# One matmul of 512 moving columns for the products of the high weights with both halves of the activations

## The chip, the cores and the metric

The kernel runs on one core of a Trainium2 chip. The metric is the device time of one launch in microseconds, the median of several runs. Profiles are of one execution, taken by the hardware profiler; the engines are TensorE (PE, its weight loads PEld), VectorE (DVE), ScalarE (ACT), GpSimd (POOL) and SyncE (SP).

## What is computed

Two transformer blocks on 256 tokens of width 2048, in float32. The first has two layers, each with 16 heads (6 of neighbourhood attention, 6 of dilated attention with rotary positions, 4 over a memory). The second has one layer: a state-space mixer beside differential attention, two gated projections, and a feed-forward part of width 11 x 512 = 5632.

```python
def first_block(x, mem, norm_g, w_in, na_rpb, mem_norm_g, w_mem_kv, w_out, final_g):
    for l in range(DEPTH):                       # 2
        h = rms_norm(x, norm_g[l])
        z = h @ w_in[l]
        ...
        mk, mv = jnp.split(mem_n @ w_mem_kv[l], 2, axis=-1)
        ...
        y = jnp.concatenate([o_na * jax.nn.silu(na_g), o_dl * jax.nn.silu(dl_g), o_m * jax.nn.silu(m_g)], axis=-1)
        x = x + y @ w_out[l]
    return rms_norm(x, final_g)

def second_block(x, ...):
        z = h @ w_in[l]
        y_ssm = s5_mixer(z[..., :o_q], ...)      # ends in y * sigmoid(y @ w_glu + b_glu)
        y_attn = diff_attention(...)
        m = (jax.nn.sigmoid(z[..., o_gs:o_ga]) * (y_ssm @ w_proj_ssm[l])
             + jax.nn.sigmoid(z[..., o_ga:]) * (y_attn @ w_proj_attn[l]))
        x = x + m @ w_out[l]
        h = rms_norm_2(x, norm2_w[l], RMS_EPS)
        x = x + (jax.nn.silu(h @ w_ffn_gate[l]) * (h @ w_ffn_up[l])) @ w_ffn_down[l]
```

## The kernel before

**Split products.** All large products run in the type fp32r, with both operands split into an upper and a lower part: w = w_hi + w_lo, x = x_hi + x_lo, and the product is w_hi x_hi + w_hi x_lo + w_lo x_hi, summed in PSUM. Activations lie with the feature on the partition: `x_hi`, `x_lo`, `m_hi`, `m_lo`, `y_hi`, `y_lo` are 16 blocks of 128 x 256 (tokens) each.

**The stream of weights.** The weights come as chunks of 128 x 1024, 8 blocks of 128 x 128, through a ring of `RING` = 4 slots. SyncE loads a chunk into `w_raw`; ScalarE rounds it to `w_hi` (line 729, in the feed-forward part 1190) once the load has landed and TensorE has released the slot's last chunk (`w_free`); VectorE subtracts to get `w_lo` (1350 and 1965); TensorE uses both. Each engine's instructions run in the order in which they are written.

**Jobs.** Most of the program is 65 periods of four jobs; a job is two chunks. `chunk` (2066) issues for each block three products of 256 columns (2075 to 2077) into the first half of a bank `z_ps`; the second half is mostly unused. A job's result is emptied by VectorE: `evac` (1371) and `evac2` (1625) multiply it by the reciprocal norm, `evac_rope` (1376) applies the rotary factors, `evac_gate` (1819) is for the gates, `evac_u` (1629) for the state-space input, `out_block` (1432) and `x3_block` (1939) add it to the residual, `mix` (1926) takes two banks' halves at once. `z_free` counts emptied jobs, and a job waits for the one four (in the heads) or two jobs (gates, projections) back. The heads' softmax, the state-space scan and the gates' activation functions run between the jobs; VectorE's order in a head, for instance, alternates two splits with a piece of attention work and one emptying. The gated unit (`P_GLU`) has jobs of another form, two results in one bank.

**The feed-forward part.** 11 groups of four hidden blocks. A group's 16 chunks of gate and up weights go through `ffn_chunk` (2409), where the activations are stationary and 512 columns of weights move (2426, 2427, 2432). Then come 8 chunks of the down product of the group ahead (`down`, 2446): chunk n of a group is number n = 2k + s, it gives two blocks b of 128 x 256, and each of them is the sum of 4 blocks of weights with three products each (2459 to 2461). VectorE adds the results to the residual `res` in `ffn_down` (1995). The four banks are s_ps, v_ps (k even) and p_ps, o_ps (k odd), one for each chunk, with b choosing the half. `down_used` counts the pairs k that were emptied.

VectorE's order around it (`ffn_group`, 2030) is, for q = 9, 10, 11: the two splits of chunks 2q+2 and 2q+3 of the group, then the emptying of pair k = q - 9, so chunks 16 + 2k and 17 + 2k. In the last group the order is the same, with the splits one pair further ahead.

```python
    if not (isinstance(g, int) and g == 0 and k < 2):
        pe.wait_ge(down_used, 4 * g + k - 1)
    ...
    for q in range(12):
        if q < 11:
            ffn_split(g, q + 1)
        ...
        if q >= 9:
            ffn_down(ffn_base(g) + 16, g - 1, q - 9)
```

## Time and profile before

| | |
|---|---|
| median of 3 runs | 2481.77 us (2481.74 to 2483.03) |
| span of the profiled execution | 2480.0 us, from first to last instruction |
| PE / PEld busy | 2440.9 / 2325.0 us |
| DVE / ACT / POOL busy | 1689.3 / 1223.0 / 623.0 us |
| granted TensorE clock, mean | 0.999 of full speed |
| DMA | 485 MB, 196 GB/s |

The profiled execution has no time of its own but its span, which is 1.8 us under the median of the runs. "Busy" is the union of the instructions' times; matmuls are pipelined, so their lengths overlap and their rate is seen in the distance between their starts. In a row of the trace, "line engine operation, output<-inputs, shape" is followed by the count; what stands in brackets at the end is the idle time of the engine just ahead and what ended it. The stages are: first block, layer 1 to about 555 us and layer 2 to 1090; attention, state space and gates of the second block to about 1515; gated unit and projections to 1735; feed-forward part to the end.

### The profile page before, as it was taken

How to read it: one execution, taken by the hardware profiler on the slowest of the kernel's cores; microseconds unless marked ns; L12 is line 12 of the kernel's file. 1: busy time of each engine (PE TensorE's matmuls, PEld its weight loads, DVE VectorE, ACT ScalarE, POOL GpSimd, SP SyncE). 2: the span in 40 equal slices, each digit the busy share in tenths (PEclk: the TensorE clock that was granted, in tenths of full speed). 3: DMA queues.
4: the chain of work that ended last, by engine and by line, in shares of the span. 5: the costliest groups of instructions: out<-in, count | busy, mean ns of one | idle time of the engine just before them, and what ended most of it. 6: DMA issues, size and time to landing. Idle time of an engine off the chain costs nothing.

```text
span 2480.0 us, 50498 instructions
## 1 busy us (share of the span) xinstructions
PE 2440.9 (98%) x18064; PEld 2325.0 (94%) x18064; DVE 1689.3 (68%) x2557; ACT 1223.0 (49%) x1818; POOL 623.0 (25%) x1007
## 2 busy tenths in 40 slices
PE   7999999999999999999999999999999999999999
PEld 7999999999999999999999999999888888888888
DVE  7876676668887777678878875665555555555555
ACT  5444444455566565566665444444444344444443
POOL 3310031257988995210012221111000000000000
PEclk9999999999999999999999999999999999999999
DMA  6765566556556655556466866765766766677764
GB/s 230 232 192 194 183 208 209 183 181 205 188 187 202 199 190 178 178 168 208 162 194 226 271 218 212 221 199 182 199 187 190 187 187 187 186 190 186 186 186 154
DMA packets 225485, 485.10 MB, mean 196 GB/s; under 512 B 22792, under 2 KB 130004, under 8 KB 225120
## 3 DMA queue, kind: packets, MB, share of 16 engines
q1 hardware_dynamic: 182912, 415.29, 54.8%
q10 hardware_dynamic: 31168, 35.66, 4.4%
q0 software_dynamic: 11296, 32.68, 4.3%
q8 instruction: 70, 1.15, 0.2%
q14 instruction: 39, 0.32, 0.0%
HBM read 455.20 MB, written 31.08 MB: 196 GB/s over the span
## 4 chain that ended last, share of the span: by engine, by line
PE 79%; DVE 8%; issue 4%; DMA 4%; ACT 3%; POOL 1%; ACTq 1%; DVEq 0%; POOLq 0%
PE z_ps L2075 15%; PE z_ps L2077 15%; PE z_ps L2076 15%; PE z_ps L2426 6%; PE z_ps L2427 6%; PE z_ps L2432 6%; DVE w_lo L1350 3%; ACT w_hi L729 1%; DMA arena<-na_pad_d 1%; PE o_ps L2114 1%; DMA na_bias_d<-arena 1%; PE o_ps L2461 1%; PE o_ps L2460 1%; PE o_ps L2459 1%; PE v_ps L2461 1%
## 5 line engine op out<-in xcount | busy, mean ns | idle before, releaser
L2075 PE MATMUL z_ps<-x_hi,w_hi 128*128 128x256 f32 x2816 | 814.8, 289 | 17.3 <-DVE w_lo L1343 10.4
L1350 DVE TENSOR_TENSOR w_lo<-w_raw,w_hi 128x1024 fp32r<-128x1024 f32 x520 | 637.4, 1253 | 262.8 <-ACT w_hi L729 261.0
L2077 PE MATMUL z_ps<-x_hi,w_lo 128*128 128x256 f32 x2816 | 798.5, 284 | 0.0
L2076 PE MATMUL z_ps<-x_lo,w_hi 128*128 128x256 f32 x2816 | 798.3, 283 | 0.0
L729 ACT ACTIVATE w_hi<-w_raw 128x1024 fp32r<-128x1024 f32 x520 | 533.9, 1052 | 282.9 <-PE z_ps L2077 241.2
L2075 PEld LDWEIGHTS z_ps<-x_hi,w_hi 128*128 128x128 f32 x2816 | 541.5, 192 | 24.1 <-issue 19.7
L2076 PEld LDWEIGHTS z_ps<-x_lo,w_hi 128*128 128x128 f32 x2816 | 541.7, 192 | 1.2
L2077 PEld LDWEIGHTS z_ps<-x_hi,w_lo 128*128 128x128 f32 x2816 | 541.4, 192 | 0.0
L1965 DVE TENSOR_TENSOR w_lo<-w_raw,w_hi 128x1024 fp32r<-128x1024 f32 x262 | 320.7, 1225 | 314.0 <-ACT w_hi L1190 314.0
L1190 ACT ACTIVATE w_hi<-w_raw 128x1024 fp32r<-128x1024 f32 x262 | 277.7, 1060 | 427.1 <-PE z_ps L2432 269.5
L2426 PE MATMUL z_ps<-w_hi,x_hi 128*128 128x512 f32 x704 | 275.0, 391 | 0.0
L2427 PE MATMUL z_ps<-w_hi,x_lo 128*128 128x512 f32 x704 | 274.2, 389 | 0.0
L2075 PE MATMUL z_ps<-y_hi,w_hi 128*128 128x256 f32 x768 | 219.5, 286 | 1.7 <-DVE y_lo L1922 1.0
L2076 PE MATMUL z_ps<-y_lo,w_hi 128*128 128x256 f32 x768 | 217.3, 283 | 0.0
L2077 PE MATMUL z_ps<-y_hi,w_lo 128*128 128x256 f32 x768 | 217.2, 283 | 0.0
L2432 PE MATMUL z_ps<-w_lo,x_hi 128*128 128x512 f32 x704 | 188.2, 389 | 0.0
L2075 PE MATMUL z_ps<-m_hi,w_hi 128*128 128x256 f32 x576 | 166.4, 289 | 4.4 <-DVE m_lo L1849 2.5
L2076 PE MATMUL z_ps<-m_lo,w_hi 128*128 128x256 f32 x576 | 163.7, 284 | 0.0
L2077 PE MATMUL z_ps<-m_hi,w_lo 128*128 128x256 f32 x576 | 163.6, 284 | 0.0
L2432 PEld LDWEIGHTS z_ps<-w_lo,x_hi 128*128 128x128 f32 x704 | 132.2, 188 | 27.5
L2427 PEld LDWEIGHTS z_ps<-w_hi,x_lo 128*128 128x128 f32 x704 | 132.3, 188 | 26.9
L2426 PEld LDWEIGHTS z_ps<-w_hi,x_hi 128*128 128x128 f32 x704 | 132.2, 188 | 26.8
(405 smaller groups left out, 4118.5 us busy)
## 6 DMA issues: line engine op xcount, KB each, us to landing
w_raw<-in_w SPq DMA_DIRECT2D x704, 512.0 KB, 4.3
w_raw<-in_w SPq DMA_DIRECT2D x80, 384.0 KB, 4.9
w_raw<-in_w SPq DMA_DIRECT2D x80, 128.0 KB, 2.9
tab_d<-arena ACTq DMA_DIRECT2D x32, 256.0 KB, 4.0
res<-tab_d POOLq DMA_DIRECT2D x16, 384.0 KB, 5.9
arena<-tab_d POOLq DMA_DIRECT2D x16, 384.0 KB, 6.1
tab_d<-arena ACTq DMA_DIRECT2D x32, 128.0 KB, 2.6
sg_d<-arena ACTq DMA_DIRECT2D x32, 128.0 KB, 5.1
```

The costliest lines, as they stand in the source:

```text
L729: act.activation(w_hi[:, n % RING, :], w_raw[:, n % RING, :], ACT.Copy).then_inc(w_hi_ready, 1)
L1190: act.activation(w_hi[:, k % RING, :], w_raw[:, k % RING, :], ACT.Copy).then_inc(w_hi_ready, 1)
L1350: dve.tensor_tensor(w_lo[:, n % RING, :], w_raw[:, n % RING, :], w_hi[:, n % RING, :].bitcast(F32), ALU.subtract).then_inc(w_lo_ready, 1)
L1965: dve.tensor_tensor(w_lo[:, k % RING, :], w_raw[:, k % RING, :], w_hi[:, k % RING, :].bitcast(F32), ALU.subtract).then_inc(w_lo_ready, 1)
L2075: pe.matmul(z, wh, hi[:, kt, :], start=(first and i == 0), stop=False)
L2076: pe.matmul(z, wh, lo[:, kt, :], start=False, stop=False)
L2077: m = pe.matmul(z, wl, hi[:, kt, :], start=False, stop=(last and i == len(kts) - 1))
L2114: m = pe.matmul(o_ps[:, 0, :], v_tok[:, k, :], probs_t[:, k, :], start=(k == 0), stop=(k == NQ - 1))
L2426: pe.matmul(z[t], x_hi[:, kt, r], hi_w[:, :, i * P:(i + 1) * P], start=(kt == 0), stop=False)
L2427: pe.matmul(z[t], x_lo[:, kt, r], hi_w[:, :, i * P:(i + 1) * P], start=False, stop=False)
L2432: m = pe.matmul(z[t], x_hi[:, kt, t * P:(t + 1) * P], lo_w[:, :, i * P:(i + 1) * P], start=False, stop=(kt == KT - 1))
L2461: m = pe.matmul(z, wl, y_hi[:, at + kt, :], start=False, stop=(kt == F_GROUP - 1))
```

## The change

The halves `x_hi` and `x_lo` (and m, y) become slices of one tensor `x_both`. In `chunk` and `down`, the products of w_hi with both are one matmul of 512 columns, into the two halves of a bank; w_lo x_hi is added into the first half. Emptying adds the halves: where the result was multiplied or rotated, a reduction over the two halves comes first, and the old operation works on its result; where it was added to the residual, a second addition follows. A new semaphore `z_added` orders the two. In the down product, each block b now fills a bank, so a chunk fills two of the four; the wait and its counts are by chunk. The gated unit keeps its three products. The starting semaphores for `ones` and `ident` become one.

```diff
-        x_hi = sb("x_hi", [P, KT, T], F32R)
-        x_lo = sb("x_lo", [P, KT, T], F32R)
...
+        x_both = sb("x_both", [P, 2, KT, T], F32R)
+        x_hi, x_lo = x_both[:, 0], x_both[:, 1]
...
+        z_banks = ctx.enter_context(nc.psum_tensor("z_ps", [P, 4, 2, T], F32))
+        a_banks = ctx.enter_context(nc.psum_tensor("a_ps", [P, 4, 2, T], F32))
+        z_ps = [z_banks[:, i] for i in range(4)]
+        s_ps, v_ps, p_ps, o_ps = (a_banks[:, i] for i in range(4))
...
+            def halves_sum(dst, z, p, c):
+
+                job_done(p, c)
+                dve.tensor_reduce(dst, z.rearrange("p a t -> p t a"), AX_X, ALU.add).then_inc(z_added, 1)
+                dve.wait_ge(z_added, added(p, c))
+
             def evac(dst, p, c, scale):
-                job_done(p, c)
-                dve.tensor_tensor(dst, z_ps[c % 4][:, 0, :], scale, ALU.mult).then_inc(z_free, 1)
+                halves_sum(dst, z_ps[c % 4], p, c)
+                dve.tensor_tensor(dst, dst, scale, ALU.mult).then_inc(z_free, 1)
...
             def out_block(p, c, l, n):
                 job_done(p, c)
-                dve.tensor_tensor(res[:, n, :], z_ps[c % 4][:, 0, :], res[:, n, :], ALU.add).then_inc(z_free, 1)
+                dve.tensor_tensor(res[:, n, :], z_ps[c % 4][:, 0, :], res[:, n, :], ALU.add).then_inc(z_added, 1)
+                dve.wait_ge(z_added, added(p, c))
+                dve.tensor_tensor(res[:, n, :], z_ps[c % 4][:, 1, :], res[:, n, :], ALU.add).then_inc(z_free, 1)
...
-                dve.tensor_tensor(pz, z_ps[c % 2][:], sg_in[c % 2], ALU.mult).then_inc(z_free, 1)
+                pair = z_banks[:, 2 * (c % 2):2 * (c % 2) + 2]
+                dve.tensor_reduce(pz, pair.rearrange("p s a t -> p s t a"), AX_X, ALU.add).then_inc(z_added, 1)
+                dve.wait_ge(z_added, added(p - 1, c))
+                dve.tensor_tensor(pz, pz, sg_in[c % 2], ALU.mult).then_inc(z_free, 1)
...
             def ffn_down(base, g, k):
 
-                dve.wait_ge(w_free, RING + base + 2 * k + 2)
-                dve.tensor_tensor(res[:, 4 * k:4 * k + 2, :], d_ps[k % 2][0][:], res[:, 4 * k:4 * k + 2, :], ALU.add)
-                dve.tensor_tensor(res[:, 4 * k + 2:4 * k + 4, :], d_ps[k % 2][1][:], res[:, 4 * k + 2:4 * k + 4, :],
-                                  ALU.add).then_inc(down_used, 1)
+                for s in range(2):
+                    pair, r = a_banks[:, 2 * s:2 * s + 2], slice(4 * k + 2 * s, 4 * k + 2 * s + 2)
+                    dve.wait_ge(w_free, RING + base + 2 * k + s + 1)
+                    dve.tensor_tensor(res[:, r, :], pair[:, :, 0, :], res[:, r, :], ALU.add).then_inc(z_added, 1)
+                    dve.wait_ge(z_added, added(P_FFN - 1, 0) + 8 * g + 2 * k + s)
+                    dve.tensor_tensor(res[:, r, :], pair[:, :, 1, :], res[:, r, :], ALU.add).then_inc(down_used, 1)
...
-            def chunk(z, p, n, kts, hi, lo, first, last, wait_kt=None):
+            def chunk(z, p, n, kts, both, first, last, wait_kt=None):
...
-                    pe.matmul(z, wh, hi[:, kt, :], start=(first and i == 0), stop=False)
-                    pe.matmul(z, wh, lo[:, kt, :], start=False, stop=False)
-                    m = pe.matmul(z, wl, hi[:, kt, :], start=False, stop=(last and i == len(kts) - 1))
+                    pe.matmul(z, wh, both[:, :, kt, :], start=(first and i == 0), stop=False)
+                    m = pe.matmul(z[:, 0, :], wl, both[:, 0, kt, :], start=False, stop=(last and i == len(kts) - 1))
...
             def down(base, g, k, at):
 
-                if not (isinstance(g, int) and g == 0 and k < 2):
-                    pe.wait_ge(down_used, 4 * g + k - 1)
                 pe.wait_ge(fg_lo, 2 * g + 2)
                 for s in range(2):
                     n = 2 * k + s
+                    if not (isinstance(g, int) and g == 0 and k == 0):
+                        pe.wait_ge(down_used, 8 * g + n - 1)
                     pe.wait_ge(w_lo_ready, base + n + 1)
                     for b in range(2):
-                        z = d_ps[k % 2][s][:, b, :]
+                        z = a_banks[:, 2 * s + b]
                         for kt in range(F_GROUP):
                             c = (F_GROUP * b + kt) * P
                             wh, wl = w_hi[:, n % RING, c:c + P], w_lo[:, n % RING, c:c + P]
-                            pe.matmul(z, wh, y_hi[:, at + kt, :], start=(kt == 0), stop=False)
-                            pe.matmul(z, wh, y_lo[:, at + kt, :], start=False, stop=False)
-                            m = pe.matmul(z, wl, y_hi[:, at + kt, :], start=False, stop=(kt == F_GROUP - 1))
+                            pe.matmul(z, wh, y_both[:, :, at + kt, :], start=(kt == 0), stop=False)
+                            m = pe.matmul(z[:, 0, :], wl, y_hi[:, at + kt, :], start=False, stop=(kt == F_GROUP - 1))
                     m.then_inc(w_free, 1)
```

The other emptyings (`evac_rope`, `evac2`, `evac_u`, `evac_gate`, `x3_block`) change in the same way, and the callers pass `x_both`, `m_both` or `y_both`.

TensorE's order in the down product, in the loop over the groups, from the end of chunk 1 to the start of chunk 2 (p_ps, o_ps, v_ps are banks; a row of REGISTER_ALU works out a wait's count); before:

```order
L2459 MATMUL v_ps<-y_hi,w_hi 128x256
L2460 MATMUL v_ps<-y_lo,w_hi 128x256
L2461 MATMUL v_ps<-y_hi,w_lo 128x256
L2449 REGISTER_ALU
L2453 REGISTER_ALU [waits fg_lo,down_used]
L2459 MATMUL p_ps<-y_hi,w_hi 128x256 [waits w_lo_ready]
L2460 MATMUL p_ps<-y_lo,w_hi 128x256
```

and now, at the same place (a_ps holds the four banks):

```order
L2481 MATMUL a_ps<-y_both,w_hi 128x512
L2482 MATMUL a_ps<-y_both,w_lo 128x256
L2474 REGISTER_ALU [waits fg_lo]
L2475 REGISTER_ALU [waits down_used]
L2481 MATMUL a_ps<-y_both,w_hi 128x512 [waits w_lo_ready]
L2482 MATMUL a_ps<-y_both,w_lo 128x256
```

Two instructions stand where three stood; the wait for `down_used` is here as before, with the count of the diff, and one more like it stands ahead of each odd chunk.

VectorE's order at the same place (q = 9 in the loop), the two splits and the emptying of the first pair; before:

```order
L1965 TENSOR_TENSOR w_lo<-w_raw,w_hi 128x1024 [waits w_hi_ready]
L1964 REGISTER_ALU
L1965 TENSOR_TENSOR w_lo<-w_raw,w_hi 128x1024 [waits w_hi_ready]
L1998 TENSOR_TENSOR res<-s_ps,res 128x512 [waits w_free]
L1999 TENSOR_TENSOR res<-v_ps,res 128x512
```

and now:

```order
L1979 TENSOR_TENSOR w_lo<-w_raw,w_hi 128x1024 [waits w_hi_ready]
L1978 REGISTER_ALU
L1979 TENSOR_TENSOR w_lo<-w_raw,w_hi 128x1024 [waits w_hi_ready]
L2014 TENSOR_TENSOR res<-a_ps,res 128x512 [waits w_free]
L2015 ISA
L2016 TENSOR_TENSOR res<-a_ps,res 128x512 [waits z_added]
L2014 TENSOR_TENSOR res<-a_ps,res 128x512 [waits w_free]
L2015 REGISTER_ALU
L2016 TENSOR_TENSOR res<-a_ps,res 128x512 [waits z_added]
```

The additions are four instead of two, each second one waits for the one ahead of it, and they stand behind the two splits as they did.

## Rows read from the trace of the kernel before

**Rows 1.** The page's first part: busy time, share of the span, instructions.
```profile
PE 2440.9 (98%) x18064; PEld 2325.0 (94%) x18064; DVE 1689.3 (68%) x2557; ACT 1223.0 (49%) x1818; POOL 623.0 (25%) x1007
```
**Rows 2.** Order of time, PE, products of 256 columns: start us, length us, instruction.
```profile
300.10 0.28 PE L2077 MATMUL z_ps<-x_hi,w_lo 128*128 128x256 f32 x1
300.22 0.28 PE L2075 MATMUL z_ps<-x_hi,w_hi 128*128 128x256 f32 x1
300.34 0.28 PE L2076 MATMUL z_ps<-x_lo,w_hi 128*128 128x256 f32 x1
```
**Rows 3.** The same view, products of 512 columns in the feed-forward part.
```profile
1807.49 0.39 PE L2426 MATMUL z_ps<-w_hi,x_hi 128*128 128x512 f32 x1
...
1808.17 0.39 PE L2427 MATMUL z_ps<-w_hi,x_lo 128*128 128x512 f32 x1
```
**Rows 4.** Busy us of each engine by stretch: stretch, length, engines, clock, DMA, GB/s.
```profile
560.00:980.00 420.00, 417.55 (x3341) 407.27 (x3340) 333.77 (x636) 255.33 (x507) 360.58 (x607) 1.00 0.60 196
1100.00:1500.00 400.00, 398.77 (x3274) 387.42 (x3270) 323.24 (x599) 219.27 (x327) 65.41 (x122) 1.00 0.65 212
...
1740.00:2480.00 740.00, 735.62 (x4285) 653.35 (x4283) 412.58 (x419) 299.57 (x305) 0.00 (x0) 1.00 0.68 186
```
**Rows 5.** PE's waits: us in total, times, longest.
```profile
PE z_ps L2075 <- DVE w_lo L1350: 8.2, 5, 2.8
PE p_ps L2105 <- DVE arena L1421: 5.3, 4, 2.3
...
PE z_ps L2140 <- DVE arena L1384: 2.2, 4, 0.6
```
**Rows 6.** Groups by line and shape, DVE: busy us, mean ns of one, idle before.
```profile
L1374 DVE TENSOR_TENSOR arena<-z_ps,rstd 128x256 f32<-128x256 f32 x88 | 36.5, 415 | 0.2
...
L1414 DVE TENSOR_REDUCE cols<-arena 128x2 f32<-128x512 f32 x32 | 22.0, 686 | 1.1
...
L1632 DVE TENSOR_TENSOR arena<-z_ps,rstd 128x256 f32<-128x256 f32 x8 | 4.9, 611 | 0.0
```
**Rows 7.** Order of time, PE, from down chunk 1 to chunk 2 of a group.
```profile
1894.22 0.28 PE L2461 MATMUL v_ps<-y_hi,w_lo 128*128 128x256 f32 x1
1894.34 0.28 PE L2459 MATMUL p_ps<-y_hi,w_hi 128*128 128x256 f32 x1
```
**Rows 8.** The same, ACT.
```profile
1894.54 1.06 ACT L1190 ACTIVATE w_hi<-w_raw 128x1024 fp32r<-128x1024 f32 x1 [1.82 <-PE v_ps L2461]
```
**Rows 9.** The same, DVE.
```profile
1895.63 1.23 DVE L1965 TENSOR_TENSOR w_lo<-w_raw,w_hi 128x1024 fp32r<-128x1024 f32 x1 [1.65 <-ACT w_hi L1190]
1896.77 0.68 DVE L1998 TENSOR_TENSOR res<-s_ps,res 128x512 f32<-128x512 f32 x1
1897.37 0.68 DVE L1999 TENSOR_TENSOR res<-v_ps,res 128x512 f32<-128x512 f32 x1
```
**Rows 10.** Order of time, a transpose on PE that waits for a DVE scale.
```profile
60.01 0.62 DVE L1421 TENSOR_SCALAR arena<-arena,cols 128x256 f32<-128x256 f32 x2
...
60.68 0.55 PE L2105 MATMUL p_ps<-ident,arena 128*128 128x128 f32 x3 [1.31 <-DVE arena L1421]
```
**Rows 11.** Order of time, PE, the products behind its longest gaps (in brackets).
```profile
344.67 0.55 PE L2105 MATMUL p_ps<-ident,arena 128*128 128x128 f32 x3 [2.27 <-DVE arena L1421]
...
557.64 0.36 PE L2075 MATMUL z_ps<-x_hi,w_hi 128*128 128x256 f32 x1 [2.82 <-DVE w_lo L1350]
...
1522.77 0.38 PE L2075 MATMUL z_ps<-m_hi,w_hi 128*128 128x256 f32 x1 [2.45 <-DVE m_lo L1849]
...
1534.01 0.36 PE L2075 MATMUL z_ps<-m_hi,w_hi 128*128 128x256 f32 x1 [2.00 <-DVE w_lo L1350]
```
**Rows 12.** Stretches behind those gaps, columns as in rows 4.
```profile
559.00:562.50 3.50, 3.50 (x19) 3.50 (x18) 1.80 (x6) 1.78 (x2) 1.45 (x5) 0.51 0.88 286
562.50:566.00 3.50, 3.50 (x28) 3.40 (x28) 3.30 (x8) 2.85 (x5) 3.28 (x6) 1.00 0.66 243
1535.00:1539.00 4.00, 4.00 (x23) 4.00 (x22) 3.02 (x5) 2.52 (x3) 0.00 (x0) 0.57 0.80 262
...
346.00:350.00 4.00, 4.00 (x36) 4.00 (x35) 2.16 (x4) 1.06 (x1) 0.52 (x1) 1.00 0.84 284
```

More of the change, by code:

```diff
@@ L2150, in head_period @@
                 mem = kind == "mem"
-                job(p, 0, m_hi if mem else x_hi, m_lo if mem else x_lo,
+                job(p, 0, m_both if mem else x_both,
                     (lambda kt: pe.wait_ge(x_lo_ready, l * KT + kt + 1)) if norm else None)
@@ L2159, in head_period @@
                     reach(pe, m_ready, 2 * h)
-                job(p, 1, m_hi if mem else x_hi, m_lo if mem else x_lo)
+                job(p, 1, m_both if mem else x_both)
                 if norm and l == 1:
@@ L2163, in head_period @@
                     column_sums(p_ps[:, 0, :], sq_sum[:, 0, :], sums_ready)
-                job(p, 2, x_hi, x_lo)
+                job(p, 2, x_both)
                 if norm and l == 0:
@@ L2305, in head_2 @@
                 p = P_QKV + i
-                job2(p, 0, x_hi, x_lo, (lambda kt: pe.wait_ge(x_lo_ready, DEPTH * KT + kt + 1)) if sums else None, 4)
+                job2(p, 0, x_both, (lambda kt: pe.wait_ge(x_lo_ready, DEPTH * KT + kt + 1)) if sums else None, 4)
                 if sums:
@@ L2312, in head_2 @@
                     values2(i)
-                job2(p, 1, x_hi, x_lo, ring=4)
+                job2(p, 1, x_both, ring=4)
                 if prev:
@@ L2317, in head_2 @@
                     output_sums(i)
-                job2(p, 2, x_hi, x_lo, ring=4)
-                job2(p, 3, x_hi, x_lo, ring=4)
+                job2(p, 2, x_both, ring=4)
+                job2(p, 3, x_both, ring=4)
                 pe.wait_ge(qk_sq_ready, i + 1)
@@ L2362, in gates @@
                 for c in range(4):
-                    job2(p, c, x_hi, x_lo)
+                    job2(p, c, x_both)
                     if attn is not None:
@@ L2387, in _ @@
                 for s in range(2):
-                    chunk(z_ps[c % 2][:, s, :], P_GLU, 2 * c + s, range(CH), m_hi, m_lo, True, True,
-                          (lambda kt: pe.wait_ge(yg_lo, kt + 1)) if c == 0 and s == 0 else None).then_inc(w_free, 1)
+                    z, n = z_ps[c % 2][:, s, :], 2 * c + s
+                    pe.wait_ge(w_lo_ready, 8 * P_GLU + n + 1)
+                    for kt in range(CH):
+                        if n == 0:
+                            pe.wait_ge(yg_lo, kt + 1)
+                        wh, wl = (w[:, n % RING, kt * P:(kt + 1) * P] for w in (w_hi, w_lo))
+                        pe.matmul(z, wh, m_hi[:, kt, :], start=(kt == 0), stop=False)
+                        pe.matmul(z, wh, m_lo[:, kt, :], start=False, stop=False)
+                        m = pe.matmul(z, wl, m_hi[:, kt, :], start=False, stop=(kt == CH - 1))
+                    m.then_inc(w_free, 1)
             pe.wait_ge(yo_lo, N_DH)
@@ L2480, in ffn_group @@
                         if not first:
-                            pe.wait_ge(down_used, 4 * (g - 1))
+                            pe.wait_ge(down_used, 8 * (g - 1))
                         turn_act(g - 1, turn_ps)
```

103 lines of the change are left out of this document (50 added, 53 removed).

## The prediction

> **What bounds the kernel now.** I read the page first: TensorE's matmuls are busy for 2440.9 of 2480.0 us, 98% [rows 1]. So the time is what TensorE takes for its matmuls plus a few waits, and VectorE and ScalarE count only where they make it wait. Next came the order of time on TensorE. A busy length of 0.28 us says little, since matmuls overlap; the distance from one start to the next is the price. A product of 256 moving columns starts 0.12 us after the one ahead, whichever operand changes [rows 2]. One of 512 columns takes 0.227 us (0.68 us for three) [rows 3]. 256 columns at 2.4 GHz are 106.7 ns and 512 are 213.3, so both sizes carry the same fixed 13.3 ns.
>
> The third view is the busy time by stretch. VectorE is busy for 334 of 420 us in layer 2 of the first block, 323 of 400 us in the attention and gate part of the second, and 413 of 740 us in the feed-forward part [rows 4]. It has room everywhere, but little in the first two. The list of TensorE's waits shows where it is late already: 5 times a weight split, 4 times a softmax scale, 4 times a rotary result [rows 5].
>
> **The saving.** Per 128 x 128 block of weights, three products of 256 columns (3 x 0.12 = 0.36 us) become one of 512 and one of 256 (0.2267 + 0.12 = 0.3467 us). It is one fixed cost, 13.3 ns, since the columns stay 768. The blocks are 520 chunks x 8, less the 8 x 8 of the gated unit that keep their form: 4096; and 11 groups x 8 chunks x 8 of the down product: 704. Together 4800 x 13.3 ns = **64.0 us less**, all of it on the engine that sets the end.
> The Trainium skill (TensorE: Matmul & The Clock Gate, section "Back-to-back issue gap") gives N/2.4 plus 2.5 ns for warm matmuls, by which the pair saves only 2.5 ns and the sum would have 12 us here. The rows disagree, 13.3 ns at both sizes, and I go by them.
>
> **The emptying.** Each result now lies in two halves of a bank. In 192 places (128 in the heads of the first block, 32 in the second block's heads, 32 gates) a reduce of 512 inputs comes ahead of the old multiplication, which waits for it. No row shows such a reduce from a bank with its inputs a half apart. The nearest is the reduce over 512 in SBUF, 0.686 us; an operation on 256 whose pattern is strided took 0.611 against 0.415 us, which for 512 inputs would add 0.39 [rows 6]. So 0.69 to 1.08 us; I take 0.69, the row with the same operation and as many inputs, and 0.04 for the wait between the two: 0.73 us. In all that is 192 x 0.73 = 140 us; the 16 mixed blocks (twice as wide, about 1.3 us each, estimated from 0.686) and 48 residual blocks with a second addition (0.45) make it about 182 us of VectorE work ahead of the feed-forward part.
> Is it hidden? Layer 2: 16 heads x 4 x 0.73 = 47 us of 86 free, and TensorE is 16 x 0.85 = 14 us quicker: 61 of 86. Second block's part: about 60 x 0.73 = 44, and 13: 57 of 77. So VectorE does not become the bound; splits run up to four ring slots ahead and take most of it. What is exposed are the 13 places of [rows 5], which have no slack: each stands behind a chain with one or two of the new reduces, so up to 1.46 us, **19 us more**. Below, nothing; above, all 182.
>
> **The down product: a new wait.** This is the step that decides. Before, a pair of chunks k fills two of four banks and waits for pair k-2 (`down_used`, 4g+k-1). Now a chunk n needs two whole banks, four banks hold two chunks, and it waits for chunk n-2 (8g+n-1). VectorE's order stays: two splits, and only then the emptying. The second of these splits is for chunk n+3 of the ring, whose slot is that of chunk n-1 (RING is 4), so ScalarE may start its upper part only when TensorE has finished chunk n-1. Thus chunk n, for n = 2, 4, 6, starts after: end of chunk n-1, upper part, lower part, two additions, in a row.
> The trace has every link of it. The last product of a second chunk starts at 1894.22 and the next chunk's first at 1894.34 [rows 7]. ScalarE starts the upper part at 1894.54 for 1.06 us [rows 8]; VectorE the lower part at 1895.63, and the first addition at 1896.77 for 0.68 us [rows 9]. The second addition now waits for the first: 1896.77 + 0.68 + 0.04 + 0.68 = 1898.17. TensorE starts 0.05 us after what it waits for (scale ends at 60.63, transpose at 60.68) [rows 10]. So the chunk starts at 1898.23 instead of 1894.34: 3.89 us late. Nothing else is queued on TensorE that could fill it: the wait stands ahead of the chunk in its order, and the upper parts behind it wait on ScalarE for that chunk, so the delay is not won back. It comes 3 times in each of 10 groups, and once more at the last group's first chunk, which follows the 10th group's directly: 31. Within the last group the splits are ahead by a pair and the emptying fits. **31 x 3.89 = 120.6 us more.** The first addition could run ahead of the splits, but does not.
>
> **The clock.** A gap of 3.7 us appears 31 times in dense work. After gaps of 2.82 and 2.00 us (at 557.64 and 1534.01, the second behind another of 2.45) the clock fell; after 2.27 us it did not [rows 11]. In the stretch after 557.64 it was granted at 0.51 (1.2 GHz mostly) with 19 products in 3.5 us, then 1.00 (2.4 GHz) with 28; behind 1534.01 it was 0.57; in the stretch after the gap of 2.27 us it stayed 1.00 [rows 12]. A gap of 3.7 us is longer than any that the clock fell after, so I let it fall each time. A fall costs 9 of 28 products' time, 1.1 us: **31 x 1.1 = 34 us more**; from 0, if it holds, to 1.75 (half of 3.5 us) each, 54 us.
> The Trainium skill (TensorE: Matmul & The Clock Gate, section "HAM oscillation — how this bites in real kernels") says that a loop of matmul bursts with waits between pays the fall in every round, and it speaks against this change: by it the 34 us are due, without it the sum is 2558. The rows after 557.64 agree with it.
>
> **The sum.** 2480.0 - 64.0 + 120.6 + 34.1 + 19 = 2589.7 us of span. The shown median of the runs is 2481.8, 1.8 above the profiled span, so I predict **2592 us**. The renamed tensors and the merged start semaphores cost nothing: they set the same addresses and one wait. Queues of SyncE and GpSimd issue the same transfers; the loads follow the lower parts, which go a chunk at a time as before.
>
> **Rivals.**
> - *The clock holds.* The gaps are followed by 5.5 us of dense work, and gaps of 2.27 us did nothing. Then 2592 - 34 = 2558. Against it: the fall after 2.82 us.
> - *The emptying is dear.* If the reduce takes 1.08 us, 75 us are added to VectorE; layer 2 then needs 61 + 25 = 86 of 86 free us, so that any unevenness reaches TensorE. With half of the added 75 exposed: about 2630.
> - *The weight loads were the fixed cost (faster).* If the 13.3 ns are spent because a load of weights needs as long as 256 columns, the second product hides behind the first's 213 ns and a block falls to its 320 ns of columns: 40 ns x 4800 = 192 us saved instead of 64, and 2592 - 128 = 2464. The point of balance is at 13.3 + 110/4800, or 36 ns saved a block. Against it: a product of 512 columns, with twice the time for the next load, shows the same 13.3 ns.
> - *The fixed cost is paid per piece.* The 512 columns of x_hi and x_lo lie in two places of SBUF. If each piece of 256 pays its 13.3 ns, nothing is saved: 2592 + 64 = 2656. Against it: a feed-forward product's 512 columns come in four pieces of 128 and take 0.227 us [rows 3].
>
> **Chances.** The forecast, stalls with the clock falling mostly: 0.58, 2570 to 2615. The clock holds: 0.22. Dear emptying: 0.10. The faster rival: 0.03. The cost per piece: 0.03. The rest, 0.04, is what I do not see, one quarter of it on the fast side. The range is to hold 8 in 10: the forecast's and the clock's cases and half of the dear one, 2545 to 2630. Faster or slower means by over 0.2%, some 5 us, which is about what this measurement can tell: faster 0.04, same 0.01, slower 0.95.
>
> **What would show it.** Right: starts of 0.227 and 0.12 us in turn on TensorE's order; in each down group three gaps of 3.7 us put down to VectorE's second addition; falls of the granted clock there; the first 1740 us shorter by some 35 us, the feed-forward part longer by some 145. Wrong: gaps in the down part much shorter than 3.7 us or fewer than 31; a reduce far from 0.69 us; weight splits waited for throughout layer 2, not in a few places; a product pair that is not 0.347 us.

## The result and the profile after

The changed kernel takes **2716.74 us** (median of 4 runs, 2711.78 to 2717.76), beside 2481.76 us of the kernel before on the same chip: 1.0943 times as long, 95% interval 1.0928 to 1.0958. That is 235 us longer where I forecast 110 longer, and above the range. The profiled execution has a span of 2716.0 us.

The page's first part and two of its groups, busy us and idle us before the group:

```profile
PE 2495.1 (92%) x13264; PEld 2123.6 (78%) x13264; DVE 1924.5 (71%) x2901; ACT 1216.9 (45%) x1818; POOL 630.7 (23%) x1007
...
L2481 PE MATMUL a_ps<-y_both,w_hi 128*128 128x512 f32 x704 | 305.6, 465 | 117.2 <-DVE res L2016 91.4
```

TensorE was busy for 98% of the span [rows 1] and is now for 92%. The group of the down product (line 2481) holds 117.2 us of idle time.

The stretches of the part ahead of the feed-forward part, and of the feed-forward part (length, busy us of PE, PEld, DVE, ACT, POOL, clock, DMA share, GB/s):

```profile
17.00:1793.00 1776.00, 1687.19 (x9628) 1450.40 (x9628) 1436.85 (x2370) 901.57 (x1487) 627.45 (x996) 0.98 0.61 192
1793.00:2716.00 923.00, 801.28 (x3618) 667.74 (x3616) 478.86 (x514) 304.45 (x311) 0.80 (x1) 0.93 0.57 150
```

The same cut lies at 1731 us in the kernel before, whose first part is this:

```profile
17.00:1731.00 1714.00, 1689.67 (x13705) 1657.39 (x13704) 1261.86 (x2115) 907.75 (x1487) 619.79 (x996) 1.00 0.62 199
```

So the first part is 62 us longer (I forecast 36 shorter) and the feed-forward part takes 923 us where it took 749, 174 longer (I forecast 145). TensorE stands idle for 89 us of the first stretch (24 before), VectorE is busy for 175 us more there, and the clock was at 0.93 of full speed in the second.

TensorE's waits of the whole span (us in total, times, longest), to be read beside [rows 5]:

```profile
PE a_ps L2481 <- DVE res L2016: 91.4, 24, 3.8
PE a_ps L2481 <- issue: 25.8, 7, 3.8
PE a_ps L2120 <- DVE arena L1428: 24.3, 11, 4.3
PE z_ps L2091 <- DVE w_lo L1348: 18.7, 27, 4.7
...
PE a_ps L2284 <- DVE arena L1678: 10.1, 8, 1.6
PE z_ps L2155 <- DVE arena L1391: 6.9, 4, 1.9
PE a_ps L2294 <- DVE arena L1667: 5.7, 5, 1.2
PE z_ps L2091 <- DVEq L1838: 5.0, 3, 2.2
```

The first two rows are the down product: 24 + 7 = 31 waits, as many as were forecast, thirty of 3.8 us and one of 2.97, the 28th (at 2652.80, in the down product of the tenth group). Below them stand the softmax scale (L1428; 5.3 us in 4 waits before), the weight splits (L1348; 8.2 in 5), and waits for VectorE that were hardly there (L1678 and L1667 in the heads of the second block, L1838 in the gates) or were shorter (the rotary result, L1391: 2.2 us in 4 waits of up to 0.6 before [rows 5], now 6.9 in 4 of up to 1.9).

The prices of the new work on VectorE (busy us, mean ns, idle before), beside [rows 6]:

```profile
L1377 DVE TENSOR_REDUCE arena<-z_ps 128x256 f32<-128x512 f32 x184 | 125.1, 680 | 0.6
L2016 DVE TENSOR_TENSOR res<-a_ps,res 128x512 f32<-128x512 f32 x88 | 60.8, 691 | 3.0
L2014 DVE TENSOR_TENSOR res<-a_ps,res 128x512 f32<-128x512 f32 x88 | 60.0, 682 | 10.1 <-PE a_ps L2482 10.1
```

The reduce takes 0.680 us, with 0.69 forecast; it was not dear. The order of time on TensorE in the last output product (start, length):

```profile
1759.71 0.39 PE L2091 MATMUL z_ps<-m_both,w_hi 128*128 128x512 f32 x1
1759.94 0.28 PE L2092 MATMUL z_ps<-m_both,w_lo 128*128 128x256 f32 x1
1760.05 0.39 PE L2091 MATMUL z_ps<-m_both,w_hi 128*128 128x512 f32 x1
```

512 columns, then 256: the starts lie 0.23 and 0.11 us apart. A period of 64 blocks takes 22.2 us there, 0.347 a block, against 23.0 before: in this stage the saving a block is the forecast one. It is less elsewhere. Over the blocks ahead of the feed-forward part whose next one starts within 0.375 us (3645 of 4096), the mean distance is 0.3505 us, so some 9.5 ns are saved a block and not 13.3.

**One stall of the down product.** VectorE, and TensorE behind it:

```profile
1889.10 1.23 DVE L1979 TENSOR_TENSOR w_lo<-w_raw,w_hi 128x1024 fp32r<-128x1024 f32 x1 [1.60 <-ACT w_hi L1188]
1890.24 0.68 DVE L2014 TENSOR_TENSOR res<-a_ps,res 128x512 f32<-128x512 f32 x1
1890.96 0.69 DVE L2016 TENSOR_TENSOR res<-a_ps,res 128x512 f32<-128x512 f32 x1
```

```profile
1887.70 0.28 PE L2482 MATMUL a_ps<-y_both,w_lo 128*128 128x256 f32 x1
1891.75 0.47 PE L2481 MATMUL a_ps<-y_both,w_hi 128*128 128x512 f32 x1 [3.78 <-issue]
```

TensorE finishes the first pair of chunks; VectorE waits 1.60 us for ScalarE's upper part, splits, adds, adds again, and only then TensorE goes on, 3.78 us later. This is the chain of [rows 7 to 9] with the two additions at its end. The stretches behind it show the clock (columns as above):

```profile
1891.75:1893.20 1.45, 1.45 (x8) 1.28 (x9) 1.18 (x2) 0.00 (x0) 0.00 (x0) 1.00 0.80 194
1893.20:1896.60 3.40, 3.40 (x13) 2.92 (x12) 0.00 (x0) 0.60 (x1) 0.00 (x0) 0.50 0.30 89
1896.60:1899.10 2.50, 2.50 (x15) 1.94 (x13) 1.22 (x1) 0.46 (x1) 0.00 (x0) 0.99 0.00 0
```

After the gap it is granted at 1.00, then at 0.50 (1.2 GHz) for 3.4 us, then at full speed again.

**Where the first part lost.** The table gives the time between the starts of the same weight splits on VectorE (line 1350 before, 1348 in the change; a period is 8 chunks of weights, and its third chunk is the mark). The last two columns belong to runs that are told of below.

| stretch (periods) | before, us | change | one half | some + squares |
|---|---|---|---|---|
| first four heads, layer 1 (0 to 4) | 98.6 | +14.1 | +0.3 | +0.1 |
| other heads, layer 1 (4 to 16) | 309.2 | -2.3 | -5.7 | -2.1 |
| output, layer 1 (16 to 20) | 108.5 | +0.3 | -2.1 | +0.3 |
| first heads, layer 2 (20 to 27) | 193.0 | +16.4 | +0.1 | -0.1 |
| other heads, layer 2 (27 to 36) | 247.3 | +0.1 | -4.7 | -0.4 |
| output, layer 2, and the second block's first head (36 to 41) | 128.1 | +9.6 | -0.5 | -2.9 |
| other heads, second block (41 to 48) | 192.0 | +17.4 | +0.6 | -0.1 |
| gates with attention (48 to 52) | 113.3 | +8.7 | -0.9 | +0.1 |
| other gates, gated unit (52 to 57) | 142.8 | -7.0 | -7.2 | -4.3 |
| projection (57 to 61) | 92.8 | +8.3 | -1.7 | 0.0 |
| last output, to the end of the part | 87.4 | -3.8 | -1.5 | -1.1 |
| sum | 1713.0 | +61.8 | -23.3 | -10.5 |

The loss is not spread evenly: six stretches lose 8 to 17 us each, the others gain or stay. The six are no places with one late wait. In the heads of the second block every period but the first is 2.4 to 3.4 us longer, most of them 2.6, which one period shows, before and now:

```profile
1210.19:1237.82 27.63, 27.55 (x222) 26.09 (x222) 22.97 (x36) 17.77 (x29) 2.06 (x4) 1.00 0.49 161
```

```profile
1257.09:1287.33 30.24, 27.30 (x157) 22.52 (x157) 25.63 (x41) 17.66 (x29) 2.07 (x4) 1.00 0.49 146
```

In the kernel before the same period took 27.63 us with VectorE busy for 22.97, so idle for 4.66. Now it takes 30.24 with 25.63 busy, idle for 4.61. VectorE's idle time hardly shrank; the 2.66 us of added work lengthened the period by 2.61. The idle time there is not room; the longest pieces of it are waits in VectorE's own order, for ScalarE:

```profile
1264.18 0.69 DVE L1658 SCALAR_TENSOR_TENSOR arena<-arena 128x512 f32<-128x512 f32 x1 [2.31 <-ACT arena L998]
...
1287.33 1.23 DVE L1348 TENSOR_TENSOR w_lo<-w_raw,w_hi 128x1024 fp32r<-128x1024 f32 x1 [1.54 <-ACT w_hi L727]
```

### The profile page after: what moved, and what is told of

Its sections match the earlier page's. It is cut to its first block, busy times and chain, and to the rows that moved or that the text cites. A ratio compares the mean times of both kernels' runs of the same rounds, so it can differ in the third digit from the quotient of the medians.

```text
span 2716.0 us, 41581 instructions
## 1 busy us (share of the span) xinstructions
PE 2495.1 (92%) x13264; PEld 2123.6 (78%) x13264; DVE 1924.5 (71%) x2901; ACT 1216.9 (45%) x1818; POOL 630.7 (23%) x1007
## 4 chain that ended last, share of the span: by engine, by line
PE 54%; DVE 22%; POOL 8%; issue 8%; ACT 6%; ACTq 1%; DMA 1%; DVEq 0%; POOLq 0%; SPq 0%
PE z_ps L2091 14%; DVE w_lo L1348 8%; PE a_ps L2481 8%; PE z_ps L2092 7%; PE z_ps L2448 6%; PE z_ps L2449 6%; PE z_ps L2454 6%; PE a_ps L2482 4%; ACT w_hi L727 3%; POOL arena L574 3%; POOL arena L571 2%; POOL arena L570 2%; DVE arena L1377 2%; ACT w_hi L1188 1%; DVE arena L1410 1%
## 5 line engine op out<-in xcount | busy, mean ns | idle before, releaser
L2091 PE MATMUL z_ps<-x_both,w_hi 128*128 128x512 f32 x2816 | 1027.3, 407 | 27.3 <-DVE w_lo L1348 10.6
L2092 PE MATMUL z_ps<-x_both,w_lo 128*128 128x256 f32 x2816 | 795.5, 282 | 0.0
L1348 DVE TENSOR_TENSOR w_lo<-w_raw,w_hi 128x1024 fp32r<-128x1024 f32 x520 | 643.1, 1272 | 171.1 <-ACT w_hi L727 169.0
L2091 PEld LDWEIGHTS z_ps<-x_both,w_hi 128*128 128x128 f32 x2816 | 537.6, 191 | 160.0 <-issue 24.6
L2092 PEld LDWEIGHTS z_ps<-x_both,w_lo 128*128 128x128 f32 x2816 | 540.3, 192 | 1.3
L2481 PE MATMUL a_ps<-y_both,w_hi 128*128 128x512 f32 x704 | 305.6, 465 | 117.2 <-DVE res L2016 91.4
L2091 PE MATMUL z_ps<-y_both,w_hi 128*128 128x512 f32 x768 | 278.1, 405 | 9.4 <-DVE w_lo L1348 7.7
L2448 PE MATMUL z_ps<-w_hi,x_both 128*128 128x512 f32 x704 | 275.1, 391 | 0.0
L2449 PE MATMUL z_ps<-w_hi,x_both 128*128 128x512 f32 x704 | 274.2, 390 | 0.0
L2482 PE MATMUL a_ps<-y_both,w_lo 128*128 128x256 f32 x704 | 221.7, 315 | 0.0
L2092 PE MATMUL z_ps<-y_both,w_lo 128*128 128x256 f32 x768 | 215.7, 281 | 0.0
L2454 PEld LDWEIGHTS z_ps<-w_lo,x_both 128*128 128x128 f32 x704 | 132.1, 188 | 27.6
L2448 PEld LDWEIGHTS z_ps<-w_hi,x_both 128*128 128x128 f32 x704 | 132.2, 188 | 27.3
L2449 PEld LDWEIGHTS z_ps<-w_hi,x_both 128*128 128x128 f32 x704 | 132.2, 188 | 27.0
```

The lines of the kernel that those rows point to most:

```text
L1348: dve.tensor_tensor(w_lo[:, n % RING, :], w_raw[:, n % RING, :], w_hi[:, n % RING, :].bitcast(F32), ALU.subtract).then_inc(w_lo_ready, 1)
L2091: pe.matmul(z, wh, both[:, :, kt, :], start=(first and i == 0), stop=False)
L2092: m = pe.matmul(z[:, 0, :], wl, both[:, 0, kt, :], start=False, stop=(last and i == len(kts) - 1))
L2448: pe.matmul(z[t], x_hi[:, kt, r], hi_w[:, :, i * P:(i + 1) * P], start=(kt == 0), stop=False)
L2449: pe.matmul(z[t], x_lo[:, kt, r], hi_w[:, :, i * P:(i + 1) * P], start=False, stop=False)
L2454: m = pe.matmul(z[t], x_hi[:, kt, t * P:(t + 1) * P], lo_w[:, :, i * P:(i + 1) * P], start=False, stop=(kt == KT - 1))
```

## The experiments

The theory after this reading has two halves. In the down product, VectorE's order makes the stalls (not the number of banks), and the stalls make the clock fall. In the first part, the emptying lengthens chains that return to their own start (VectorE to ScalarE or TensorE and back) and that were already as long as TensorE's pace. The rivals: the banks are too few; the long product itself is slow, by its place in SBUF or otherwise; VectorE's sum of work counts, and not its order.

**The down product emptied a chunk at a time** (run e1_down_order), VectorE's order in a group of the feed-forward part:

```diff
-def ffn_split(g, q):
+def ffn_split(g, q, ahead=None):
     for k in (2 * q, 2 * q + 1):
+        if ahead is not None:
+            ffn_down(*ahead, k % 2)
         dve.wait_ge(w_hi_ready, ffn_base(g) + k + 1)
...
-                    if q >= 9:
-                        ffn_down(ffn_base(g) + 16, g - 1, q - 9)
...
```

The loop of `ffn_group` passes the chunk that is to be emptied as `ahead`; the last group's order is turned in the same way.

> The changed kernel, with VectorE's order in the down product turned round: each chunk is emptied on its own, ahead of the weight split that waits for the same chunk, where before two splits came ahead of the emptying of two chunks. Banks, waits of TensorE and the number of additions are unchanged. Theory A (the order makes the stalls): two additions of 0.69 us end well inside the 2.77 us of the next chunk, so all 31 stalls of 3.84 us go (119 us) and the falls of the clock in that part go with them (the 704 product pairs there took 58 us more than at their median spacing): 2716.7 - 177 = about 2540 us, and the feed-forward part is some 5 us shorter than in the kernel before. Rival B (two chunks in four banks are too few, in whatever order): stalls stay, above 2690 us. Rival C (the clock falls for another reason than the gaps): only the stalls go, about 2598 us.

Measured: 2536.93 us, 1.0219 times the kernel before (1.0202 to 1.0236); 2540 was expected by theory A. The feed-forward part, in the columns of above:

```profile
1791.00:2534.60 743.60, 739.10 (x3618) 622.30 (x3616) 477.25 (x514) 304.72 (x311) 0.80 (x1) 1.00 0.70 187
```

It takes 743.6 us where the kernel before took 749, and the clock is at 1.00. No wait of TensorE is listed in it. VectorE's order there:

```profile
1889.70 0.69 DVE L2017 TENSOR_TENSOR res<-a_ps,res 128x512 f32<-128x512 f32 x1
1890.31 1.22 DVE L1981 TENSOR_TENSOR w_lo<-w_raw,w_hi 128x1024 fp32r<-128x1024 f32 x1
1891.79 0.69 DVE L2015 TENSOR_TENSOR res<-a_ps,res 128x512 f32<-128x512 f32 x1 [0.27 <-PE a_ps L2485]
```

The one wait in these rows is for TensorE. So two banks a chunk are enough, and rivals B and C fall: the order made the stalls, and with the stalls the falls of the clock went as well. The merged product is then worth 5 us in this part: its blocks start 0.353 us apart here, in the mean of 692 of the 704.

**Only one half emptied** (run e2_one_half), for each of the results ahead of the feed-forward part:

```diff
-                dve.tensor_reduce(dst, z.rearrange("p a t -> p t a"), AX_X, ALU.add).then_inc(z_added, 1)
-                dve.wait_ge(z_added, added(p, c))
-                dve.tensor_tensor(dst, dst, scale, ALU.mult).then_inc(z_free, 1)
+                dve.tensor_tensor(dst, z[:, 0, :], scale, ALU.mult).then_inc(z_free, 1)
```

> The changed kernel, but ahead of the feed-forward part VectorE empties only the first half of each bank, with the instructions of the kernel before; what is left out of the computation is the sum with the products of the high weights and x_lo. TensorE's matmuls and the down product are unchanged. Theory A (the longer emptying on VectorE is what makes the first part 62 us longer instead of shorter): the first part keeps the saving of 10 ns in each of 4096 pairs, 41 us, and the feed-forward part starts at about 1690 us instead of 1793; the whole takes 2716.7 - 103 = about 2614 us. Rival B (the matmul of 512 columns itself, its bank or the clock lengthens the first part): the feed-forward part starts at about 1790 us still, the whole takes 2705 or more.

Measured: 2633.94 us (ratio 1.0608, 1.059 to 1.0625), 83 us less than the changed kernel where A had 103 and B under 12. The column "one half" of the table shows it: the first part falls from +61.8 to -23.3, and of the six losing stretches none loses more than 0.6. The emptying, and what followed from it, was 85 us. But the stretches of the second block's heads (+0.6) and the second layer's output (-0.5) do not gain either, though their matmuls are quicker. With the old emptying VectorE's chain takes there what it took before, and that was as much as TensorE took: a quicker TensorE alone wins nothing in those places. The stretch of the first part:

```profile
17.00:1708.00 1691.00, 1658.59 (x9624) 1437.85 (x9623) 1262.09 (x2115) 906.99 (x1487) 616.79 (x996) 0.99 0.63 202
```

TensorE's busy time is 31 us below that of the kernel before (1689.67), where 4096 blocks at 0.347 us would give some 52. The blocks do not start so close in this run either: the mean of those that follow one another without a wait is 0.351 us, which gives 38. Of the 7 us that are still missing, slow clock (0.50 for 17 us of this stretch, where the kernel before has 7) takes about 5.

**The down product alone** (run e3_only_down): the changed code with a switch for each stage, which leaves the merged matmul and the two-step emptying to the down product:

```diff
+MERGED = ('down',)
...
-                    pe.matmul(z, wh, both[:, :, kt, :], start=(first and i == 0), stop=False)
+                    if two:
+                        pe.matmul(z, wh, both[:, :, kt, :], start=(first and i == 0), stop=False)
+                    else:
+                        pe.matmul(z[:, 0, :], wh, both[:, 0, kt, :], start=(first and i == 0), stop=False)
+                        pe.matmul(z[:, 0, :], wh, both[:, 1, kt, :], start=False, stop=False)
```

> The kernel before, with the down product alone in the changed form (one matmul of 512 columns, two banks a chunk, two additions, VectorE's order as changed). Theory A (the two parts are independent): 31 stalls of 3.84 us and the same slow clock, the feed-forward part 174 us longer, the first part as before: 2481.8 + 174 = about 2656 us. Rival B (part of the loss in the feed-forward part comes from the state in which the changed first part leaves the clock or the weights): clearly less, 2627 us (by my forecast's price of a fall, 1.1 us instead of 1.9) or lower.

Measured: 2655.3 us (ratio 1.0694, 1.0676 to 1.0712), theory A to 1 us. Its feed-forward part, 924 us at a clock of 0.93, is that of the changed kernel: the loss of that part does not depend on what the change does ahead of it, and the two add up.

**High and low part side by side** (run e4_adjacent):

```diff
-        y_both = sb("y_both", [P, 2, KT, T], F32R)
+        y_lie = sb("y_lie", [P, KT, 2, T], F32R)
+        y_both = y_lie[:].rearrange("p k a t -> p a k t")
```

> The changed kernel, with the high and low parts of y and of the mixed activations side by side in SBUF (each tile's 256 high columns next to its 256 low columns), so that the 512 moving columns of a matmul in the output, projection and down products are one run; x keeps its two places. A pair of 512 and 256 columns was measured at 0.350 us (0.354 in the down product), where my sum had 0.347. Theory A (two places cost the few ns): the pairs of y fall to 0.347 us, 704 x 7 ns + some 2000 x 3 ns = up to 11 us less, 2706 us. Rival B (the place does not matter): spacing and time as now, 2717 us within 3.

Measured: 2713.41 us against 2716.74, with ratios to the kernel before of 1.0935 (1.0916 to 1.0954) and 1.0943 (1.0928 to 1.0958): no difference that can be told. In the last output product, whose operand lies in one run there, these two blocks are 64 apart:

```profile
1757.52 0.40 PE L2093 MATMUL z_ps<-m_lie,w_hi 128*128 128x512 f32 x1
...
1780.13 0.40 PE L2093 MATMUL z_ps<-m_lie,w_hi 128*128 128x512 f32 x1
```

That is 22.6 us, 0.353 a block, where the changed kernel with its two places takes 22.2. Over all blocks ahead of the feed-forward part the mean distance is 0.3505 us in both. Theory A falls: one run is no quicker. The few ns have another cause, which is open. The same product of the last output takes 22.2 us in the changed kernel and in the run e6_squares below, and 22.6 in the runs e1, e2, e5 and e7, with the operands in the same places.

**The merged product in some stages** (run e5_some): by the same switch, the table's gaining or level stretches (heads 4 to 15 and output of layer 1, the gates from the fifth on, the last output), and the down product in the turned order.

```diff
-MERGED = ('down',)
+MERGED = ('h0b', 'o0', 'gb', 'x', 'down')
```

> The merged matmul only where the changed kernel's stages came out shorter or level by the starts of its weight chunks: heads 4 to 15 and the output of the first layer, the later gates, the last output product, and the down product with VectorE's order turned round as in the run above; everywhere else three products and one emptying as in the kernel before. Theory A (a stage loses only where the chain of VectorE is as long as TensorE's pace): the gains read from the stages add up, 4.3 + 6.6 + 2.4 + 5.3 = 18.6 us, 2481.4 - 18.6 = about 2463 us. Rival B (what these stages gained was only the catching up of earlier losses): only the down product's 5 us stay, 2476 us or more.

Measured: 2470.77 us, ratio 0.9958 (0.9946 to 0.9971), faster than the kernel before by 11 us, where A had 19 and B 5. The down product's 5 us are there in full (the feed-forward part is 744 us again). The rest falls short of A: the gates with the merged product, for instance, gain 3 us instead of the 6.6 that were read from a stretch which followed a losing one. That this difference was catching up, as B has it, fits the numbers but was not tried by itself.

**ScalarE's squares behind the splits** (run e6_squares), on the changed kernel with the turned order. In the second layer's output one turn in the changed kernel is this, on VectorE and on ScalarE:

```profile
1071.16 0.42 DVE L1443 TENSOR_TENSOR res<-z_ps,res 128x256 f32 x1
...
1074.01 2.83 DVE L1348 TENSOR_TENSOR w_lo<-w_raw,w_hi 128x1024 fp32r<-128x1024 f32 x2 [1.02 <-ACT w_hi L727]
```

```profile
1071.82 0.51 ACT L732 ACTIVATE x_both<-res,gains  x1 [2.94 <-DVE res L1443]
1072.23 0.50 ACT L736 ACTIVATE arena<-res,final_g 128x256 f32 x1
1072.63 0.40 ACT L737 ACTIVATE arena<-res 128x256 f32 x1
1072.94 1.99 ACT L727 ACTIVATE w_hi<-w_raw 128x1024 fp32r<-128x1024 f32 x2
1077.87 0.51 ACT L732 ACTIVATE x_both<-res,gains  x1 [2.94 <-DVE res L1443]
```

The second addition (L1443) releases ScalarE's x_hi (L732); two squares follow, then two upper splits, VectorE's lower splits behind them, then the next two additions, which release the next x_hi: 6.05 us from 1071.82 to 1077.87. TensorE needs 16 x 0.353 = 5.65 us for its two chunks. In the kernel before the same turn took 5.60 us:

```profile
1044.05 0.51 ACT L734 ACTIVATE x_hi<-res,gains  x1 [2.49 <-DVE res L1434]
...
1049.65 0.51 ACT L734 ACTIVATE x_hi<-res,gains  x1 [2.48 <-DVE res L1434]
```

TensorE needed 16 x 0.36 = 5.76 there, so the loop had 0.16 us of room, and the second addition brought 0.45. The edit, on ScalarE (`out_square` holds the two squares, which stood in `out_block`):

```diff
 for c in range(4):
     split_hi(po + i, c + 1)
+    if l == 1:
+        out_square(l, 4 * i + c - 2)
     out_block(po + i, c - 1, l, 4 * i + c - 1)
```

> The changed kernel with the turned order of the down product (2536.9 us), and in the output part of the second layer ScalarE takes its squares of a residual block after the next weight splits instead of ahead of them; VectorE's work is the same. Theory A (a loop of ScalarE and VectorE sets the pace there: upper split 1.0 ahead, two lower splits 2.83, two additions 0.86, x_hi 0.5, two squares 0.8, with the waits 6.06 us a turn by the trace, against 16 x 0.350 = 5.60 of TensorE): without the squares a turn of the loop takes about 5.2 us, TensorE sets the pace again, and the stage (start of chunk 288 to start of chunk 328) falls from 137 to about 126 us: about 2526 us. Rival B (VectorE's sum of work is what counts, not the loop): no change, 2537 us.

Measured: 2527.28 us (ratio 1.0186, 1.0172 to 1.0201), 2526 expected by A. The stretch took 126.8 us, against 136.2 in the run with the turned order alone. ScalarE now:

```profile
1069.73 0.51 ACT L732 ACTIVATE x_both<-res,gains  x1 [1.58 <-DVE res L1455]
1070.15 1.06 ACT L727 ACTIVATE w_hi<-w_raw 128x1024 fp32r<-128x1024 f32 x1
1072.04 1.06 ACT L727 ACTIVATE w_hi<-w_raw 128x1024 fp32r<-128x1024 f32 x1 [0.82 <-PE z_ps L2107]
...
1075.38 0.51 ACT L732 ACTIVATE x_both<-res,gains  x1 [1.58 <-DVE res L1455]
```

A turn takes 5.65 us, and the second split waits 0.82 us for TensorE: the pace is TensorE's again. The turn is as long as TensorE's 16 x 0.353 = 5.65. VectorE's work is the same, both additions are still there, and the stretch is no longer than in the kernel before (128.1). Rival B falls: what was short was no engine's time, it was the loop.

**Some stages, with the squares moved** (run e7_some_squares), the version that follows from all this: the squares as in the diff above, and

```diff
-MERGED = ('h0b', 'o0', 'gb', 'x', 'down')
+MERGED = ('h0b', 'o0', 'o1', 'gb', 'x', 'down')
```

> As the kernel with the merged matmul in some stages, and in the second layer's output too, there with ScalarE's squares behind the weight splits. Theory A: another 16 x 16 x 10 ns = 2.5 us less, about 2460 us. Rival B (the loop of that stage still sets its pace): 2463 to 2472 us.

Measured: **2466.78 us**, ratio 0.9939 (0.9927 to 0.9952): 15 us faster than the kernel before. It is 4 us below the run without the second layer's output, though the two intervals overlap. The whole time lies where B had it, but the stretch itself speaks for A: it is 2.9 us shorter than before, and ScalarE's turn in it is 5.65 us, TensorE's pace. The last column of the table shows where the gain lies, beside 5.2 us in the feed-forward part (744.0 against 749.2): 4.3 in the gates and the gated unit, 2.9 in the second layer's output, 2.1 in the first layer's heads, 1.1 in the last output. The 2460 was not reached, since it was reckoned from the 2463 that the run e5_some had not reached.

**Two products of four** (run e8_two_of_four), in the heads of the second block of the kernel before:

```diff
+                if c < 2:
+                    dve.tensor_reduce(dst, z_ps[c % ring].rearrange("p a t -> p t a"), AX_X, ALU.add).then_inc(z_added, 1)
...
                 dve.tensor_tensor(dst, z, rstd[:], ALU.mult).then_inc(z_free, 1)
```

> The kernel before, with the merged matmul in two of the four products of each of the 8 heads of the second block alone (the first two); the stage lost 19.5 us in the changed kernel, where all four are merged. Theory A (VectorE works through one closed order there, as long as TensorE's period, so that every added reduce lengthens the period): half of it, 9.8 us, about 2491 us. Rival B (these two products stand in the chain to the scores, the others have slack): all of it, about 2501 us. Rival C (the other way round, or VectorE has room): 2482 us or less.

Measured: 2489.61 us, 8 above the 2481.8 of the kernel before on that chip (ratio 1.0031, 1.0019 to 1.0043); A had 2491, B 2501, C 2482. One period of these heads, to be set beside the two above:

```profile
1214.57:1243.38 28.81, 27.50 (x189) 24.37 (x189) 24.27 (x39) 17.78 (x29) 2.07 (x4) 1.00 0.51 156
```

VectorE has 1.30 us more work than in the kernel before, the period is 1.18 us longer, and VectorE's idle time is 4.54 us where it was 4.66. Over the stretch the two added reduces cost 7.3 us beside the 17.4 of all four, so somewhat under half. B falls. The other two products were not merged by themselves; that theirs count alike is taken from the difference.

## Why the prediction was wrong

The direction was right (0.95 for slower), and so were the waits of the down product; the size was short by 125 us: 98 in the first part, 29 in the feed-forward part, less 2 that I had added for the median. By terms, the emptying was 82 short (101 against 19), the clock 28 (62 against 34), the saving was 20 too large (44 against 64), and the waits were 3 too long.

- **The saving: right in kind, 20 us too large.** 0.347 us a block, as forecast, was the mean of the last output product alone; it is 0.3505 in the first part and 0.353 in the down product, so 39 + 5 = 44 us in place of 64.0. I had read the price of a product of 512 columns beside others of 512, and of 256 beside others of 256, and no row had the two in turn. The Trainium skill (TensorE: Matmul & The Clock Gate, section "Back-to-back issue gap") gives 2.5 ns as the gap of a single warm matmul, and says that in a stream of weight loads and matmuls the spacing is set by both; an estimate by the 2.5 ns alone has 64 blocks saving 0.2 us. The measurement decides: 0.4 us at 0.353 a block, 0.85 in the last output.
- **The emptying's price: right.** 0.680 us for the reduce, 0.69 for the addition, and 175 us of added work on VectorE ahead of the feed-forward part, where I had 182. The rivals of a dear emptying, of a cost per piece and of the hidden weight load are all out.
- **"So VectorE does not become the bound; splits run up to four ring slots ahead and take most of it": this step failed**, and with it the term of 19 us. I compared added work with VectorE's free time over a long stretch (47 of 86 us in layer 2, 44 of 77 in the second block). The free time was not to be had: in the two stretches that were followed round, it consists of waits inside VectorE's own order, and there the ring does not help, since the upper split that fills it stands in the same loop. With 39 us saved and the first part still 62 longer, the exposed part was 101 us, five times the term; the run that empties one half alone gives 85 of the first part's time back. I had even the bound in hand (182 us, all of it exposed), but drew the range without it.
- **The down product: right, to 3%.** 31 stalls forecast and 31 found; 117.2 us of waits against 120.6. The cause that I gave, two splits ahead of the emptying, is shown by the run that turns the order alone. I also wrote that the first addition could run ahead of the splits "but does not"; letting each chunk's additions do so was the whole remedy.
- **The clock: the mechanism right, the term too small.** It fell at each of the 30 gaps of 3.8 us (not behind the one of 2.97), and in the run with the turned order the part was granted 1.00. The feed-forward part is 174 us longer; less 117 of waits and with the 5 saved, 62 us are left, 2.1 us a fall instead of 1.1. Two things were mis-sized. A fall can last longer than the one stretch of 3.5 us that I had looked at: the clock was at 0.50 for 137 us of the part, 4.6 us a fall (twenty falls lasted 3.4 us and ten 6.8). And it takes more in that time. At 0.50 the blocks start 0.640 us apart instead of 0.353:

```profile
2663.30 0.63 PE L2481 MATMUL a_ps<-y_both,w_hi 128*128 128x512 f32 x1
...
2663.94 0.63 PE L2481 MATMUL a_ps<-y_both,w_hi 128*128 128x512 f32 x1
```

So 137 us at that pace lose 137 x (1 - 0.353 / 0.640) = 61 us. My 9 of 28 products counted records that only reach into the stretch [rows 12]; by their starts 17 products lie in the 3.5 us, where 29 fit at full speed. My upper bound of 54 us took one such stretch a fall and was below the truth. The Trainium skill (the same page, section "HAM oscillation — how this bites in real kernels") says that a loop of bursts with waits between pays for the fall in each round; the changed kernel agrees in 30 of 31 rounds, at 2.1 us a round.
- **The rivals.** "The clock holds" is out. So is the faster rival: a block takes 0.347 to 0.353 us and not the 0.320 of its columns. That the change is worth 15 us where the emptying is kept off the loops has nothing to do with that rival.
- **The range** reached to 2630 for a dear emptying with half of 75 us exposed. It should have held a case of VectorE's loops with nearly all of the 182 us exposed, which by my own numbers lay near 2590 - 19 + 182 = 2750.

What stays open: by waits (89 - 24 = 65 us more idle time of TensorE in the first part) and by slow clock (at 0.50 for 61 us, where the kernel before has 7; about 25 us) 90 of the 101 us are named. The rest was not traced, and neither was what makes a block take 0.353 us in one place and 0.347 in another. The run with one half emptied shows the emptying as the cause in all six losing stretches; the loop itself was followed in two of them, the second layer's output and the second block's heads. In the other four it is argued, not shown.

## What to carry over

An engine's free time in a stretch says nothing of how much can be added to it. Follow its order once round to the same instruction, waits included, and set the length of that turn beside the pace of the engine that sets the end: only the difference is room (0.16 us of 5.76 in the second layer's output, next to none of 27.6 in the second block's heads), and in these two places work that was added beyond it showed in full or nearly. Where it does not fit, look first at what stands in the turn without need (two squares, or splits ahead of an emptying): changing the order alone won 180 us in the down product and 10 in the second layer's output.

## What I had not expected of the hardware

The clock does not go by the length of a gap alone. In the second layer's first heads of the changed kernel TensorE waited at the same place in several periods (order of time, idle before in brackets):

```profile
626.88 0.43 PE L2155 MATMUL z_ps<-ident,arena 128*128 128x128 f32 x2 [1.87 <-DVE arena L1391]
...
716.16 0.66 PE L2120 MATMUL a_ps<-ident,arena 128*128 128x128 f32 x4 [1.12 <-DVE arena L1428]
718.62 0.43 PE L2155 MATMUL z_ps<-ident,arena 128*128 128x128 f32 x2 [1.80 <-DVE arena L1391]
```

and the stretches behind these waits were granted, in the columns of above:

```profile
626.90:630.40 3.50, 3.50 (x22) 3.01 (x22) 3.29 (x8) 1.64 (x8) 3.32 (x5) 1.00 0.29 88
...
718.60:722.40 3.80, 3.78 (x15) 3.21 (x16) 3.59 (x8) 1.63 (x8) 3.62 (x5) 0.56 0.28 89
```

After 1.87 us the clock stayed, after 1.80 us it fell to the lower level for most of the stretch. The 1.80 us had another wait close ahead of them, of 1.12 us, and the 1.87 had none. It is the same in the two periods between: the clock fell after 1.92 us (at 657.45) behind a wait of 1.13, and stayed after 1.82 us (at 688.17) with none ahead. From [rows 11, 12] (2.27 us without, 2.82 with a fall) I had taken it that a gap of under 2.3 us by itself does nothing, which these four places bear out; that the wait ahead is what made the difference was not tried. One gap of the down product shows the same from the other side: after 2.97 us (at 2652.80), with dense work ahead, the clock stayed at 1.00, although it had fallen after 2.82 in the kernel before.
